# The first two tiles of the attention output projections, interleaved by row block in other PSUM banks

**Trace summary.** How to read it: one execution, slowest core, us unless ns; L and a number is a source line. 1 busy time by engine, 2 the same in 40 slices (tenths; PEclk the granted TensorE clock), 3 DMA queues, 4 the chain that set the end, 5 groups by cost and what they waited for, 6 DMA issues and landing times.

```text
span 3310.9 us, 37555 instructions
## 1 busy us (share of the span) xinstructions
PE 3037.7 (92%) x14920; PEld 2457.6 (74%) x14920; DVE 1561.3 (47%) x2257; ACT 1187.2 (36%) x1712; POOL 0.2 (0%) x4
## 2 busy tenths in 40 slices
PE   6999667999999988998999999679999997799999
PEld 4778555899999976656788877447888775378887
DVE  3121565555245344443655545855434448654343
ACT  3111233333133237433433444544323344533232
POOL 0000000000000000000000000000000000000000
PEclk9999778999999999999999999889999999899999
DMA  6664000121122211001232312002223220022233
GB/s 235 228 214 165 4 1 23 58 63 66 59 63 64 70 44 40 29 1 61 83 105 92 103 69 77 7 20 89 99 93 100 84 74 29 1 83 98 93 99 105
DMA packets 67183, 255.86 MB, mean 77 GB/s; under 512 B 7456, under 2 KB 11168, under 8 KB 66368
## 3 DMA queue, kind: packets, MB, share of 16 engines
q1 hardware_dynamic: 67008, 253.46, 22.8%
HBM read 251.33 MB, written 2.10 MB: 77 GB/s over the span
## 4 chain that ended last, share of the span: by engine, by line
PE 86%; DVE 6%; ACT 3%; issue 2%; DMA 1%; SPq 0%; DVEq 0%; ACTq 0%
PE psum L486 70%; DVE arena L1264 2%; ACT temps L933 2%; DVE row_stats L1264 2%; PE psum L525 1%; PE psum L753 1%; PE psum L772 1%; PE psum L621 1%; DVE temps L1264 1%; PE psum L750 1%; PE psum L895 1%; DMA arena<-in_ada_first 1%; ACT arena L933 1%; PE psum L673 1%; PE psum L687 1%
## 5 line engine op out<-in xcount | busy, mean ns | idle before, releaser
L486 PE MATMUL psum<-arena_r,w_hi 128*128 128x512 f32 (+1 forms) x7640 | 2083.7, 372 | 49.2 <-DVE arena_r L1264 47.3
L486 PEld LDWEIGHTS psum<-arena_r,w_hi 128*128 128x128 f32 x7640 | 1402.2, 189 | 278.7 <-issue 92.9
L486 PE MATMUL psum<-arena_r,w_lo 128*128 128x512 f32 (+1 forms) x3820 | 1265.3, 367 | 0.0
L1264 DVE TENSOR_TENSOR w_lo<-w_raw,w_hi 128x1024 fp32r<-128x1024 f32 (+3 forms) x367 | 453.8, 1237 | 780.6 <-ACT w_hi L933 780.5
L486 PEld LDWEIGHTS psum<-arena_r,w_lo 128*128 128x128 f32 x3820 | 710.4, 189 | 85.7
L933 ACT ACTIVATE w_hi<-w_raw 128x1024 fp32r<-128x1024 f32 (+3 forms) x367 | 391.8, 1068 | 826.5 <-DMA w_raw<-in_weights 826.4
L1264 DVE SCALAR_TENSOR_TENSOR temps<-psum,vectors,temps 128x511 f32<-128x511 f32 x352 | 228.0, 679 | 142.7 <-ACT temps L933 139.6
L933 ACT ACTIVATE arena<-psum 128x768 f32<-128x768 f32 (+2 forms) x135 | 97.8, 728 | 273.3 <-PE psum L621 109.3
L933 ACT ACTIVATE temps<-psum,vectors 128x512 f32<-128x512 f32 (+1 forms) x132 | 112.2, 850 | 171.8 <-PE psum L486 170.1
L933 ACT ACTIVATE temps<-temps 128x512 f32<-128x512 f32 (+1 forms) x165 | 113.5, 688 | 97.7 <-DVE temps L1264 95.5
L933 ACT ACTIVATE temps<-psum 128x512 f32<-128x512 f32 (+1 forms) x134 | 80.9, 647 | 155.5 <-PE psum L486 134.4
(11 more groups left out here) (135 smaller groups left out, 1945.6 us busy)
## 6 DMA issues: line engine op xcount, KB each, us to landing
w_raw<-in_weights SPq DMA_DIRECT2D x275, 512.0 KB, 3.4
w_raw<-in_weights SPq DMA_DIRECT2D x64, 704.0 KB, 4.0
temps<-in_ada SPq DMA_DIRECT2D x40, 512.0 KB, 3.6
modulation_weights<-in_ada SPq DMA_DIRECT2D x40, 512.0 KB, 3.7
arena<-in_ada_first SPq DMA_DIRECT2D x4, 2048.0 KB, 23.8
X<-in_xt SPq DMA_DIRECT2D x1, 3072.0 KB, 12.7
phase_constants<-in_const SPq DMA_DIRECT2D x3, 768.0 KB, 5.0
w_raw<-in_weights SPq DMA_DIRECT2D x12, 192.0 KB, 2.3
```

Of the source, the lines that this page charges most:

```text
L486: last = mm(lin_at(t, segs, slots)[:, s:s + m], w[:, c], x(k, s, m), start=(k == 0 and a == 0), stop=(k == n_k - 1 and a == 2))
L1264: op(*args, **kw).then_inc(*C.out(signal))
```

**Timings so far.**

| | before |
|---|---|
| time, median of 3 runs | 3313.34 us (3308.76 to 3321.47) |
| time of the profiled execution | 3312.66 us |
| span in its profile | 3310.9 us |
| TensorE matmuls (PE) busy | 3037.7 us, 92% |
| TensorE weight loads (PEld) busy | 2457.6 us, 74% |
| VectorE (DVE) busy | 1561.3 us, 47% |
| ScalarE (ACT) busy | 1187.2 us, 36% |
| chain that ended last | PE 86%, DVE 6%, ACT 3%, issue 2%, DMA 1% |
| mean granted TensorE clock | 0.961 of full speed |

**Computes.**

```python
# layer 1 (GLA): o is normalised per head and gated
o = rmsnorm(o, out_norm).reshape(B, L, GLA_HEADS * GLA_DV)
out = (o * jax.nn.silu(r)) @ w_out                       # 1024 x 1024
...
# layer 2 (MLA)
o = block_softmax_attention(q, k, v)
out = o.reshape(B, L, MLA_HEADS * MLA_V) @ w_out         # 1024 x 1024
...
x = x + g1[:, None, :] * o
...
# layers 3 and 4
yb = rmsnorm_2(yb, subln[l]) * (1.0 - lambda_init)       # yb: differential heads
y = jnp.concatenate([ya.reshape(B, S, SWA_Q), yb.reshape(B, S, DIFF_V)], axis=-1)
x = x + jnp.einsum('bsm,md->bsd', y, w_out[l])           # 1024 x 1024
```

**Modification.**

`linear` can run two tiles at once: for each row block it runs the three matmuls of the first tile and then those of the second. `residual` on TensorE now takes its first tiles in that way (`first=2`), and waits for each row block by itself, in GLA, MLA and the second block; the feed-forward networks' own `residual` calls keep `first=1`. In MLA and the second block the projection's tiles lie in PSUM banks 4 to 7 (`upper=4`) instead of 0 to 3. In GLA the sums of squares move from `pair(2)` to `pair(3)`. The wait for the windowed half of the second block, between its two attentions, stays.

```diff
-        def lin_at(t, segs, slots):
+        def lin_at(t, segs, slots, upper=0):
             if segs is ALL:
                 return pair(t % slots)
-            return PS[:, t % 4, :] if slots == 4 else PS[:, 2 * (t % 2), :]
+            return PS[:, upper + t % 4, :] if slots == 4 else PS[:, 2 * (t % 2), :]
...
-            def linear(n, segs, hi, lo, free, slots, ready=None, between=None):
+            def linear(n, segs, hi, lo, free, slots, ready=None, between=None, upper=0):
...
-                                last = mm(lin_at(t, segs, slots)[:, s:s + m], w[:, c], x(k, s, m),
+                                last = mm(lin_at(t, segs, slots, upper)[:, s:s + m], w[:, c], x(k, s, m),
                                           start=(k == 0 and a == 0), stop=(k == n_k - 1 and a == 2))
...
             for h in range(GH):
                 pe.wait_ge(*C.next("sq_summed"))
                 for s, n in pieces(ALL):
-                    last = mm(pair(2)[:, s:s + n], ones, T[:, 0, s:s + n], start=True, stop=True)
+                    last = mm(pair(3)[:, s:s + n], ones, T[:, 0, s:s + n], start=True, stop=True)
                 last.then_inc(*C.out("sum_done"))
             yr = progress("h_done", 8)
 
-            def residual(segs, hi, lo, ready=None):
-
-                for m in range(8):
-                    linear(1, segs, hi, lo, "free_v", 4, ready if m == 0 else None)
-
-            residual(ALL, lambda k, a, n: hi(k, Y0 + a, n), lambda k, a, n: lo(k, Y0 + a, n), yr)
+            def residual(segs, hi, lo, ready=None, first=1, upper=0):
+
+                linear(first, segs, hi, lo, "free_v", 4, ready, upper=upper)
+                for _ in range(first, 8):
+                    linear(1, segs, hi, lo, "free_v", 4, upper=upper)
+
+            residual(ALL, lambda k, a, n: hi(k, Y0 + a, n), lambda k, a, n: lo(k, Y0 + a, n), yr, 2)
...
             values(7)
             for name in ("nm_made", "e_made", "p_made", "pt_made"):
                 C.n[name] += 32
-            C.n["y_done"] += 8
-            pe.wait_ge(*C.at("y_done"))
-            residual(ONLY_X, hi_of(NX), lo_of(NX))
+            residual(ONLY_X, hi_of(NX), lo_of(NX), progress("y_done", 8), 2, 4)
             ffn(ONLY_X)
...
                 for name in ("nm_made", "e_made", "p_made", "pt_made"):
                     C.n[name] += 16
-                C.n["y_done"] += 4
-                pe.wait_ge(*C.at("y_done"))
-                residual(ONLY_X, hi2, lo2)
+                C.n["y_done"] -= 4
+                residual(ONLY_X, hi2, lo2, progress("y_done", 8), 2, 4)
                 ffn(ONLY_X)
```

More of the change, by code:

```diff
@@ L1081, in _ @@
                 act.wait_ge(*C.next("sum_done"))
-                inverse_root(T[:, 2, :], pair(2), 256, "rs_made")
+                inverse_root(T[:, 2, :], pair(3), 256, "rs_made")
                 if h + 1 < GH:
@@ L1309, in add_square, with residual @@
                 step(tt, "sq_added", SQSUM[:, 0:nt], SQSUM[:, 0:nt], T[:, 4 + m % 2, 0:nt], ALU.add, after=C.at("sq_added"))
-            def residual(segs, gate, squares):
+            def residual(segs, gate, squares, upper=0):
                 nt = width(segs)
@@ L1317, in residual @@
                         x = X[:, m, s[0]:s[1]]
-                        step(stt, "free_v" if s is segs[-1] else "dve_own", x, lin_at(t, segs, 4)[:, s[0]:s[1]], gate(m, s), x,
+                        step(stt, "free_v" if s is segs[-1] else "dve_own", x, lin_at(t, segs, 4, upper)[:, s[0]:s[1]], gate(m, s), x,
                              ALU.mult, ALU.add)
@@ L1592, in _ @@
             low(7)
-            residual(ONLY_X, mod_col(1, 16), True)
+            residual(ONLY_X, mod_col(1, 16), True, 4)
             ffn(1, 1, ONLY_X, mod_gain(1, 1), mod_col(1, 24), mod_col(1, 40))
@@ L1687, in _ @@
                 low(3)
-                residual(ONLY_X, one, True)
+                residual(ONLY_X, one, True, 4)
                 ffn(2, l, ONLY_X, lambda k, s: v_("g_ffn", l * 8 + k), zero, one, last=l == 1)
```

**Forecast.** TensorE sets the end and stands still before the output projections until all eight row blocks are split. Waits -8.6, clock -3.5 and late weights +1 sum to -11 us (0.33%): 3302 us, range 3292 to 3313.

**Effect.** Change in run time: -0.42%.

| | before | after |
|---|---|---|
| median | 3314.80 us (7 runs, 3308.76 to 3321.47) | 3303.32 us (7 runs, 3299.61 to 3306.29) |
| span of the profiled execution | 3310.9 us | 3304.5 us |
| TensorE matmuls busy | 3037.7 us, 92% | 3040.5 us, 92% |
| mean granted TensorE clock | 0.961 | 0.960 |

The ratio is 0.9958, with a 95% interval of 0.9947 to 0.9970: faster by 0.42%, about 14 us (9.9 to 17.6). The two medians are 11.5 us apart, which lies inside that interval.

A forecast was written before the change was run, and what follows sets the result against it.

The forecast's parts named there:

- The waits: Before the first projection matmul, 1.4 us in latent attention and 3.6 us in each second-block layer would disappear: -8.6 us.
- The clock: In both second-block layers, most of 2.1 us lost to the lowered clock behind the wait would return: about -3.5 us.
- Weights arriving late: Two tiles end together and free weight slots together; load and split 5.7 us against 6.4 us available: +1 us allowed.
- The way to the other side: In each of three parts the fourth tile waits a whole load and split, 3 times 5.7 us: +8.5 us, 3322 us.
- GLA: Gated part, first block's first layer: already waits by row block with TensorE busy 8.00 of 8 us, so interleaving gives nothing.
- The interleaving: In the output projections, two tiles over seven ready blocks, 42 matmuls in 10.0 us, would hide the last block's 3.6 us chain.

**Why the prediction was nearly right.**

The main cause of the gain: before, TensorE stood still in front of the output projections until the last row block of the attention's result was split, for 1.4 us in the latent attention and 3.6 us in each of layers 3 and 4, and behind the two long waits its clock was at half for 6.0 and 5.7 us more. After the change seven blocks are multiplied meanwhile. With interleaving and banks kept but all blocks of the latent attention and of layers 3 and 4 awaited again the kernel took 3317.95 us against 3316.0 before (ratio 1.0005, 0.9996 to 1.0014), so the wait is the cause. The change itself measured 3303.3 us against 3314.8, ratio 0.9958 (0.9947 to 0.9970); forecast were 3302 us and -11 us. The mechanism was right; of the terms of the sum one was clearly too small.

- **The waits, forecast at -8.6 us: right.** TensorE's waits in front of the projections' matmuls fell from 1.4, 3.6 and 3.6 us to none, and the waits of that line over the span from 47.3 to 38.4 us.
- **The clock, forecast at -3.5 us for two layers: the mis-sized term, about -6.0 us.** Each of the two projections became 6.5 us shorter, of which 3.6 are the wait and 3.0 the clock (50.26 - 3.60 - 43.67 = 2.99 us in layer 3). The prediction took the rate behind the slow stretch, 21 matmuls in 5.00 us, for full speed; the granted clock in that stretch was still 0.89, and at 1.00 there are 23 to 24. It also counted the loss inside the first 5 us only (2.1 us a layer), though the clock stayed at half for 6.0 us in layer 3, of which half, 3.0 us, is lost, and it expected only most of its 2.1 us back. Measured alone, with the old order and 14 matmuls that nobody reads put inside each wait, the clock stayed at 1.00 and each projection fell from 50.3 to 47.5 us, though it began no earlier: 2.8 us for the clock by itself. That kernel as a whole took 3313.2 us against 3316.0 (ratio 0.9990, 0.9980 to 0.9999).
- **The clock's two levels.** Behind the wait the granted clock was 0.50 and 12 matmuls stood in 5 us; without it 1.00 and 23. The Trainium skill, in "TensorE: Matmul & The Clock Gate", section "Part 1: The HAM clock gate", says that TensorE's clock runs at 1.2 GHz when the engine has been idle and at 2.4 GHz when it is busy; the rows agree, with half as many matmuls at 0.50. A 0.72 or 0.89 in a row is a mean over a stretch in which the clock rose: in steps of half a microsecond the trace of the kernel before has 0.50 in layer 3 up to 2216.0 us and 1.00 from 2216.5 us on, with 0.92 in the one step between.
- **Weights arriving late, forecast at +1 us: next to nothing, 0.04 us in the layer looked at.** Two tiles that end together free their slots together, and the fourth tile's weights were split 5.8 us after their load began, where 5.7 us were estimated. The time until TensorE needs them, 27 matmuls, was put at 6.4 us with the same slow rate; at 0.227 us each it is 6.1 us. In layer 3 the weights were ready at 2223.30 us and their first matmul came at 2223.43, with 0.17 us of idle time in the weight load ahead of it: just in time, without a margin. The matmuls' own waits for split weights in the whole span were 1.8 us in one place, as before. The way to the other side, three stalls of 5.7 us, did not come about.
- **GLA, forecast at nothing: 0.4 us.** The projection took 67.50 us after the change and 67.93 before. In the variant with one tile, where the clock was full from the start, TensorE was idle for 0.3 us while the last head was split, and the projection took 67.93 us; two tiles leave no such gap. In the kernel before TensorE was never idle there, but its clock was 0.95 in the first 8 us, so in that pair of executions the 0.4 us may be the clock's as well. The three traces with one tile took 67.93, 67.93 and 67.87 us and the two with two tiles 67.50 and 67.47, but in two of those three the clock was at half for the first 0.9 us: which of the two it is stays open.
- **The interleaving, which the prediction counted on to cover the chain (42 matmuls, 10 us), isn't needed in layers 2 to 4.** One tile's seven blocks take 4.8 us and the chain 3.6: with waiting by block and one tile at a time the kernel took 3301.8 us, ratio 0.9957 (0.9943 to 0.9971), the same as the change within the intervals. What pays is waiting by block.

The terms as measured in the traces are 0.4 + 1.6 + 6.6 + 6.5 = 15.1 us, and the runs give about 14 (9.9 to 17.6). The forecast of 11 us was thus 4 us short in the traces, and its errors all lie on one side: the clock too small by 2.5 us, 1 us set aside for weights that cost next to nothing, and 0.4 us in GLA. That the medians differ by 11.5 us, so near to it, is partly luck, as the stretches that no one touched scatter by 9 us between traces. The two profiled executions differ by 6.4 us only, because stretches that no one touched took 8.7 us more in the second. Five traces, of these two kernels and three variants, show the untouched stretches at 3097, 3106, 3105, 3101 and 3102 us in all, the one with 3101 made the same gain in the projections, and the one with 3105, in which TensorE waits for all blocks, made 1.9 us of it: this looks like scatter between executions, and no run shows that anything is given back. That their clock differs (0.96 in the slower, 0.98 in the faster of the long stretches) is in the rows; why it does was not tried.

What the other banks are for was not tried: with the old ones the first tiles could lie in banks 2 and 3, from which ScalarE and VectorE still read the last attention output. The Trainium skill, in "PSUM — Partial Sum Buffer", section "PSUM bank collisions raise a hardware error", says that two engines must not touch the same bank on the same partitions at once, even at different addresses; no run here shows it. As for time, banks and interleaving together are worth nothing without the waiting by block (ratio 1.0005 with all blocks awaited).

**What to carry to other kernels.**

Where a long product follows a chain of small steps by head, let it wait block by block: most of the blocks are there, and the last one's chain (3.6 us here) disappears as soon as the work on the others is longer (4.8 us with one tile). Price a wait of TensorE with the clock behind it, here mostly 3.0 us and once 1.5 us for 3.6 us of standing still, and take the full rate from a stretch whose granted clock is 1.00 (0.227 us a matmul here). When two tiles are run together, work out when their slots' next weights are needed; here they came 0.13 us ahead of their first matmul.

**What the runs showed of the hardware that was not expected.**

The clock behind a wait cost nearly as much as the wait: 2.99 us behind 3.60 us in layer 3, and 2.8 us when measured alone. The wait of 1.4 us in the latent attention cost no clock at all (1.00 over the projection's 45.26 us). With all blocks awaited again, the same 3.60 us of idle time left a mean clock of 0.50 in the next 5 us in layer 3 and 0.72 in layer 4 of the same execution, and the projections took 50.23 and 48.76 us: the clock was back at 1.00 from 5.7 us behind the first matmul in one and from 2.9 us in the other.
